# VectorE makes all low parts of the weights in the four feed-forward stages

## What was changed

For chunks of the four feed-forward stages (and the first chunk of the stage behind each) VectorE subtracts all 2048 columns and GpSimd none. GpSimd's counter of finished low parts then counts only the chunks in which it has a share, and the waits of SyncE and TensorE on it are renumbered or left out. Ahead of each feed-forward loop SyncE waits once until GpSimd has finished all its earlier chunks. GpSimd's loop over a feed-forward stage is gone; its loop for the experts is kept.

```diff
@@ -117,8 +117,23 @@
 RESID_OF = {"ffn1_0": 4 * NT, "diff": 5 * NT, "ffn2_0": 6 * NT, "ffn1_1": 7 * NT, "na": 8 * NT, "ffn2_1": 9 * NT}
 
 
+DVE_ONLY = ("ffn1_0", "ffn2_0", "ffn1_1", "ffn2_1")
+
+
+def pool_part(n):
+
+    return not any(START[name] <= n <= START[name] + dict(PHASES)[name] for name in DVE_ONLY)
+
+
+def pool_count(n):
+
+    return sum(pool_part(i) for i in range(n + 1))
+
+
 def lo_cut(n):
 
+    if not pool_part(n):
+        return CHUNK
     return LO_V + 128 if START["moe"] <= n < START["ffn1_0"] else LO_V
 
 
@@ -475,7 +490,8 @@
 
                     sp.wait_ge(hi_done, shifted(n - RAW + 1, it, 6))
                     sp.wait_ge(lo_v_done, shifted(n - RAW + 1, it, 6))
-                    sp.wait_ge(lo_p_done, shifted(n - RAW + 1, it, 6))
+                    if it is None or pool_part(n):
+                        sp.wait_ge(lo_p_done, shifted(pool_count(n - RAW), it, 6))
                 for part, src, k in parts:
                     sp.dma_start(view(raw[:, n % RAW, :], part, k), src).then_inc(raw_landed[n % RAW], 16)
 
@@ -519,6 +535,7 @@
 
                 load(n, gate_up(name, 0, 0, None))
                 load(n + 1, gate_up(name, 0, 4, None))
+                sp.wait_ge(lo_p_done, pool_count(n - 1))
                 with sp.Fori(0, (groups - 1) // 2) as it:
                     step(n + 2, 0, it)
                     step(n + 5, 1, it)
@@ -574,7 +591,8 @@
 
             def weights(n, it=None):
                 pe.wait_ge(lo_v_done, shifted(n + 1, it, 6))
-                pe.wait_ge(lo_p_done, shifted(n + 1, it, 6))
+                if pool_part(n):
+                    pe.wait_ge(lo_p_done, shifted(pool_count(n), it, 6))
 
             def turn_one(name, i):
 
@@ -2690,6 +2708,8 @@
 
             def lo_parts(n):
 
+                if not pool_part(n):
+                    return
                 pool.wait_ge(hi_done, n + 1)
                 for c0 in range(LO_V, CHUNK, 256):
                     c = slice(c0, c0 + 256)
@@ -2699,6 +2719,8 @@
 
             def lo(n, it=None):
 
+                if it is None and not pool_part(n):
+                    return
                 pool.wait_ge(hi_done, shifted(n + 1, it, 6))
                 pool.tensor_tensor(w_lo[:, n % SPLIT, lo_cut(n):CHUNK], raw[:, n % RAW, lo_cut(n):CHUNK],
                                    w_hi[:, n % SPLIT, lo_cut(n):CHUNK].bitcast(F32), ALU.subtract).then_inc(lo_p_done, 1)
@@ -2762,21 +2784,14 @@
                     link(pool.tensor_tensor(view, view, more, ALU.mult))
                 link(pool.tensor_tensor(view, view, gain_, ALU.mult))
 
-            def swiglu(name):
-                base, groups = START[name], FFN[name]
-                peel = name == "ffn2_1"
-
-                def splits(n, it=None):
-                    for k in range(2, 8 if it is not None else 5):
-                        if n + k < CHUNKS:
-                            lo(n + k, it)
-
+            def experts():
+                base = START["moe"]
                 split_through(base + 3)
-                with pool.Fori(0, (groups - 1) // 2 - peel) as it:
-                    splits(base + 2, it)
-                for g in range((groups - 1) // 2 * 2 - 2 * peel, groups - 1):
-                    splits(base + 2 + 3 * g)
-                ahead[0] = base + 3 * groups + 1
+                with pool.Fori(0, 15) as it:
+                    for k in range(4, 10):
+                        lo(base + k, it)
+                lo(base + 94)
+                lo(base + 95)
 
             pool.memset(zeros[:, :], 0.0).then_inc(zeros_ready, 1)
             pool.wait_ge(const_landed, 16)
@@ -2815,12 +2830,13 @@
             inverse_rms("cross")
             split_through(START["cross_out"] + 3)
             inverse_rms("moe")
-            swiglu("moe")
+            experts()
+            ahead[0] = START["moe"] + 3 * MOE_GROUPS + 1
             split_through(START["moe"] + 3 * MOE_GROUPS + 1)
             inverse_rms("final")
             split_through(START["moe"] + 3 * MOE_GROUPS + 2)
             final_and_next()
-            swiglu("ffn1_0")
+            ahead[0] = START["ffn1_0"] + 3 * FF_GROUPS + 1
             inverse_rms("ffn1_0_p", START["ffn1_0"] + 3 * FF_GROUPS + 1, True)
             inverse_rms("diff", START["ffn1_0"] + 3 * FF_GROUPS + 3)
             split_through(START["diff_in"] + 13)
@@ -2836,16 +2852,16 @@
             split_through(START["diff_out"] + 4)
             inverse_rms("diff_p", START["diff_out"] + 5, True)
             inverse_rms("ffn2_0")
-            swiglu("ffn2_0")
+            ahead[0] = START["ffn2_0"] + 3 * FF_GROUPS + 1
             inverse_rms("ffn2_0_p", START["ffn2_0"] + 3 * FF_GROUPS + 1, True)
             inverse_rms("ffn1_1")
-            swiglu("ffn1_1")
+            ahead[0] = START["ffn1_1"] + 3 * FF_GROUPS + 1
             inverse_rms("ffn1_1_p", START["ffn1_1"] + 3 * FF_GROUPS + 1, True)
             inverse_rms("na", START["ffn1_1"] + 3 * FF_GROUPS + 3)
             split_through(START["na_out"] + 4)
             inverse_rms("na_p", START["na_out"] + 5, True)
             inverse_rms("ffn2_1")
-            swiglu("ffn2_1")
+            ahead[0] = START["ffn2_1"] + 3 * FF_GROUPS + 1
             inverse_rms("ffn2_1_p")
 
 
```

## The computation

```python
D_MODEL, SEQ, D_FF = 1024, 256, 2816

def _swiglu(x, wg, wu, wd):
    return (jax.nn.silu(x @ wg) * (x @ wu)) @ wd

for i in range(2):
    g = norm_g[i]
    h = h + 0.5 * _rmsnorm(_swiglu(_rmsnorm(h, g[0]), ffn1_wg[i], ffn1_wu[i], ffn1_wd[i]), g[1])
    ...                                                # attention
    h = h + 0.5 * _rmsnorm(_swiglu(_rmsnorm(h, g[4]), ffn2_wg[i], ffn2_wu[i], ffn2_wd[i]), g[5])
```

## Where the time went without the edit

| | |
|---|---|
| median of 3 runs | 1589.22 us |
| profiled execution | 1590.02 us, span 1588.2 us |
| mean granted TensorE clock | 0.987 |
| busy: TensorE, VectorE, ScalarE, GpSimd | 1509.5, 918.0, 797.5, 869.5 us |
| GpSimd's low parts, in one piece (L2703) | 274 x 2790 ns = 761.9 us |
| GpSimd's low parts, in three pieces (L2696) | 30 x 925 ns = 27.0 us |
| VectorE's low parts (L1900) | 284 x 1841 ns = 520.8 us |
| chain that ended last | PE 81%, DVE 10%, issue 4%, ACT 3%, POOL 2% |

### Profiler output for the unedited kernel

How to read it: one execution, slowest core, us unless ns; L and a number is a source line. 1 busy time by engine, 2 the same in 40 slices (tenths; PEclk the granted TensorE clock), 3 DMA queues, 4 the chain that set the end, 5 groups by cost and what they waited for, 6 DMA issues and landing times.

```text
span 1588.2 us, 20876 instructions
## 1 busy us (share of the span) xinstructions
PE 1509.5 (95%) x7233; PEld 1228.3 (77%) x7237; DVE 918.0 (58%) x1044; ACT 797.5 (50%) x911; POOL 869.5 (55%) x438
## 2 busy tenths in 40 slices
PE   5989987999999999999998999999999999999998
PEld 4767776777777778888777788888888777888886
DVE  4473667999778763334667733356333675763333
ACT  4543445776767654444547544445444445454442
POOL 4445523666999855555633555556555562155553
PEclk9989998999999999999999999999999999999999
DMA  9531424999999965555532765556555562255540
GB/s 325 206 129 64 137 94 161 331 346 320 325 341 356 337 213 193 191 185 186 190 128 81 257 222 183 190 179 213 185 185 185 170 227 81 85 194 186 185 159 27
DMA packets 186088, 315.71 MB, mean 199 GB/s; under 512 B 14480, under 2 KB 105248, under 8 KB 185888
## 3 DMA queue, kind: packets, MB, share of 16 engines
q1 hardware_dynamic: 180064, 301.21, 55.3%
q10 hardware_dynamic: 5952, 13.52, 2.5%
HBM read 313.65 MB, written 1.05 MB: 198 GB/s over the span
## 4 chain that ended last, share of the span: by engine, by line
PE 81%; DVE 10%; issue 4%; ACT 3%; POOL 2%; DMA 0%; DVEq 0%; ACTq 0%; SPq 0%; POOLq 0%
PE psum L571 18%; PE psum L573 18%; PE psum L572 18%; PE psum L792 5%; PE psum L794 5%; PE psum L793 5%; DVE sb_w_lo L1900 4%; PE psum L1161 1%; PE psum L929 1%; PE psum L779 1%; ACT sb_w_hi L1471 1%; PE psum L931 1%; PE psum L930 1%; PE psum L617 1%; PE psum L1083 1%
## 5 line engine op out<-in xcount | busy, mean ns | idle before, releaser
L2703 POOL TENSOR_TENSOR sb_w_lo<-sb_raw,sb_w_hi 128x768 fp32r<-128x768 f32 (+1 forms) x274 | 761.9, 2790 | 584.2 <-ACT sb_w_hi L1471 584.1
L1900 DVE TENSOR_TENSOR sb_w_lo<-sb_raw,sb_w_hi 128x1280 fp32r<-128x1280 f32 (+1 forms) x284 | 520.8, 1841 | 324.9 <-ACT sb_w_hi L1471 324.2
L1471 ACT ACTIVATE sb_w_hi<-sb_raw 128x2048 fp32r<-128x2048 f32 x284 | 543.4, 1915 | 266.2 <-PE psum L573 125.4
L571 PE MATMUL psum<-sb_w_hi,sb_x_hi 128*128 128x512 f32 x1344 | 537.5, 400 | 11.5 <-DVE sb_w_lo L1900 5.0
L573 PE MATMUL psum<-sb_w_hi,sb_x_lo 128*128 128x512 f32 x1344 | 526.6, 392 | 0.0
L572 PE MATMUL psum<-sb_w_lo,sb_x_hi 128*128 128x512 f32 x1344 | 526.0, 391 | 0.0
L571 PEld LDWEIGHTS psum<-sb_w_hi,sb_x_hi 128*128 128x128 f32 x1344 | 254.1, 189 | 69.8 <-issue 9.3
L573 PEld LDWEIGHTS psum<-sb_w_hi,sb_x_lo 128*128 128x128 f32 x1344 | 253.6, 189 | 54.7
L572 PEld LDWEIGHTS psum<-sb_w_lo,sb_x_hi 128*128 128x128 f32 x1344 | 254.4, 189 | 49.4
L792 PE MATMUL psum<-sb_w_hi,sb_h_r 128*128 128x512 f32 x352 | 137.9, 392 | 0.4
L794 PE MATMUL psum<-sb_w_hi,sb_h_r 128*128 128x512 f32 x352 | 137.1, 389 | 0.0
(11 more groups left out here) (309 smaller groups left out, 1370.8 us busy)
## 6 DMA issues: line engine op xcount, KB each, us to landing
sb_raw<-ffn_wg SPq DMA_DIRECT2D x88, 512.0 KB, 3.7
sb_raw<-ffn_wu SPq DMA_DIRECT2D x88, 512.0 KB, 4.7
sb_raw<-ffn_wd SPq DMA_DIRECT2D x88, 512.0 KB, 4.1
sb_raw<-w_expert_gate SPq DMA_DIRECT2D x64, 512.0 KB, 3.9
sb_raw<-w_expert_up SPq DMA_DIRECT2D x64, 512.0 KB, 4.8
sb_raw<-w_expert_down SPq DMA_DIRECT2D x64, 512.0 KB, 4.3
sb_raw<-w_in SPq DMA_DIRECT2D x24, 512.0 KB, 10.9
sb_raw<-diff_w_in SPq DMA_DIRECT2D x24, 512.0 KB, 4.3
```

What stands on the lines that cost most here:

```text
L571: pe.matmul(bank, xh, wh, start=first, stop=False)
L1471: act.activation(w_hi[:, n % SPLIT, :], raw[:, n % RAW, :], ACT.Copy).then_inc(hi_done, 1)
L1900: dve.tensor_tensor(w_lo[:, n % SPLIT, 0:lo_cut(n)], raw[:, n % RAW, 0:lo_cut(n)], w_hi[:, n % SPLIT, 0:lo_cut(n)].bitcast(F32), ALU.subtr ...
L2703: pool.tensor_tensor(w_lo[:, n % SPLIT, lo_cut(n):CHUNK], raw[:, n % RAW, lo_cut(n):CHUNK], w_hi[:, n % SPLIT, lo_cut(n):CHUNK].bitcast(F3 ...
```

## Timing with the edit

Slower: a run takes 0.53% more time than it did.

The changed kernel took 1597.44 us (median of 5 runs, 1596.24 to 1599.45) against 1589.22 us before: a ratio of 1.0053, with a 95% interval of 1.0043 to 1.0064. It is slower by about 8.2 us, beyond the range that was given and beyond 0.2%.

A forecast was written before the change was run, and what follows sets the result against it. The prediction took TensorE to bound the four feed-forward stages, with VectorE's queue on the path only in the seams into them. Three seams at 0.65 us gave about +2 us: 1591.1 us, 80% range 1588.4 to 1593.6.

The forecast's parts named there:

- The bodies of the stages neither lose nor win: Inside feed-forward stages TensorE is the bound; faster splitting wins at most about 0.4 us per stretch, longer splits cost nothing behind matmuls.
- One long split takes about 2.2 us: VectorE's split of 2048 columns: 2.4 us at most by columns, 2.2 us after taking off some fixed cost.
- In a seam the split of the second chunk costs about 0.65 us: Seams into three feed-forward stages: split 0.75 us longer delays the transposes, about 0.1 us returns; about +2 us in all.
- the sum: Whole predicted change: three seams into feed-forward stages at 0.65 us each, about +2 us, under 0.2%.
- The second long split and the later residual: In each seam, they push the hidden product past its transposes: another 0.75 us or more per seam, about 1594 us.
- GpSimd without its share would disturb VectorE less: In each seam into a feed-forward stage, a VectorE sum no longer disturbed by GpSimd gives back about 0.1 us.
- VectorE stays far from full, none of its longer splits lies on the path in the stages, and the seams into the attentions are unchanged: VectorE's 76.75 us grow by some 25, off the path; seams into the attentions keep GpSimd's share.

## Afterwards

### Why the prediction was wrong

The kernel became slower by 8.2 us (1597.44 against 1589.22) because at the borders of the feed-forward stages VectorE's queue is the path, and the change put a 0.80 us longer split into it up to four times at each, once of these in the way of a small GpSimd operation on the path. With GpSimd's share given back in only the twelve chunks at the borders, and the other 122 chunks still split whole by VectorE, the kernel took 1590.28 us, a ratio of 1.0002 (0.9992 to 1.0011) to the kernel before.

- **The bodies of the stages neither lose nor win: right.** TensorE was busy for 150.00 of 150 us with 680 matmuls in the same stretch of the second stage, before and after, though VectorE rose from 53.68 to 75.53 us. That kernel with only the borders given back shows it as a time too; in the two stretches of its trace that hold all twelve chunks it took 0.05 us more than the kernel before, and the changed kernel 8.78 us more.
- **One long split takes about 2.2 us: right.** A split of 2048 columns took 2.20 us on the chain and 2.29 us by the trace, against 1.40 and 1.48 for 1280 columns.
- **In a seam the split of the second chunk costs about 0.65 us, three times about 2 us: right in mechanism, slightly short.** From the start of that split to the transposes behind it the second stage's seam took 3.58 us before and 4.32 us after, 0.74 us more, and the other two seams 0.72 and 0.73 us more: 2.2 us. TensorE's direct waits for the split were 2.3 us. This was the whole of the sum, and the sum was where it failed: this is a quarter of the loss.
- **The second long split and the later residual were put aside as an unlikely case, at 0.75 us a seam: this step failed.** It is what happened, in all three seams. Behind both splits VectorE's queue has the residual, and behind that hang the next norm and the first hidden product; TensorE waited 1.37 us for that product in each of the three seams, 4.1 us in all. There was no slack to take it up: before the change ScalarE's gate followed the table load behind the residual's square within 0.02 us, and the transposes the hidden product within 0.05 us. With the second and third chunk given back the kernel took 1592.51 us, TensorE's wait for the second chunk's split was gone, and 1.8 of the 4.1 us stayed; by the trace that won 4.5 us, 2.2 of them for the second chunk and 2.3 for the third, 0.77 us a seam. So the price was right, and putting it aside was the mistake.
- **GpSimd without its share would disturb VectorE less; that VectorE disturbs GpSimd was left out: an omission.** The rest of that wait comes from the split of the fourth chunk. GpSimd's small operation for the norm took 1.18 us and ended 0.05 us after VectorE's split, and ScalarE's gate waited 0.70 us for it; before it took 0.38 us, behind a shorter split, and the gate did not wait. With the fourth chunk alone given back it took 0.38 us again, the wait fell from 4.1 to 1.9 us, and the kernel took 1596.01 us. That time alone does not stand clear of the changed kernel's; by the trace the return won 2.1 us.
- **VectorE stays far from full, none of its longer splits lies on the path in the stages, and the seams into the attentions are unchanged: this step failed at the ends of the stages.** The range of whole chunks includes the first chunk behind a stage. VectorE splits it ahead of the last hidden product's low part, for which TensorE then waited 0.83 us at the end of three stages, 2.5 us in all. With only these three chunks given back the kernel took 1594.89 us; by the trace that won 2.1 us. A mean of half busy over a stage (75.53 of 150 us after the change) says nothing of its last group, in which no gate and up matmuls stand between the transposes and the down product.

The three waits add up to 8.9 us. Of the 8.78 us of loss in the trace, 2.2 are the split that the prediction counted, 2.3 the second split, 2.1 GpSimd's delayed operation and 2.1 the ends of the stages; the medians differ by 8.2 us.

### What to carry to other kernels

When work moves to an engine with time to spare, go through its queue at every border of a stage, operation by operation, and add each lengthened one to the chain that passes through it; the average load is a statement about the body. A chain through several engines that fits without slack before the change will show every added piece, and a case priced as a tail (here the second split of each seam) is to be checked in the rows for slack before it is called unlikely. Here the body could have been moved at no cost and no gain (1590.28 us), so moving the share was only worth considering chunk by chunk.

### What the runs showed of the hardware

The two engines take turns on their splits. Before the change GpSimd's 768 columns took 3.15 us when they started beside VectorE's 1.49 us split (745.80), and 1.85 us when they ran without one, in the seam into the second stage:

```profile
899.13 1.85 POOL L2703 TENSOR_TENSOR sb_w_lo<-sb_raw,sb_w_hi 128x768 fp32r<-128x768 f32 x1
```

The difference, 1.30 us, is nearly VectorE's split. The small operation above is the same: 128 x 1 values took 1.18 us behind VectorE's long split, and 0.38 us when only the tail of a short one was left. The Trainium skill, page "SBUF — State Buffer", section "SBUF: two separate sides", says that the port pair shared by VectorE and GpSimd is an exclusive lock held for a whole instruction, also for a VectorE operation with two inputs in SBUF against a GpSimd operation that reads there; the traces agree, with the numbers just given. So GpSimd's share had bought no parallel work in the body (3.15 us for a chunk split by both, against 2.29 us by VectorE alone), only a shorter instruction in VectorE's queue, and that is what the borders needed.

In the neighbourhood attention the granted clock differed between executions that do the same there. Before the change, from 1362 us on (each row a stretch of 2 us, with the busy time of each engine and PEclk as the share of full clock):

```profile
core 0: us, PE busy (x) PEld busy (x) DVE busy (x) ACT busy (x) POOL busy (x), PEclk, DMA share, GB/s
1362.00:1364.00 2.00, 0.84 (x8) 0.60 (x7) 1.58 (x8) 0.52 (x3) 0.00 (x0) 1.00 0.00 0
1364.00:1366.00 2.00, 1.91 (x13) 1.91 (x14) 2.00 (x3) 0.57 (x3) 0.00 (x0) 0.77 0.04 8
1366.00:1368.00 2.00, 2.00 (x12) 2.00 (x11) 1.09 (x3) 0.60 (x1) 0.00 (x0) 0.50 0.27 72
1368.00:1370.00 2.00, 2.00 (x17) 1.96 (x17) 0.35 (x2) 0.96 (x2) 0.00 (x0) 0.88 0.98 337
```

and after it, the same stretch of work:

```profile
1368.00:1370.00 2.00, 0.75 (x7) 0.52 (x6) 1.85 (x7) 0.88 (x3) 0.00 (x0) 1.00 0.00 0
1370.00:1372.00 2.00, 2.00 (x21) 2.00 (x20) 1.92 (x3) 0.81 (x3) 0.00 (x0) 1.00 0.00 0
```

TensorE was as idle ahead of it in both (busy for 0.76 of the 2 us up to 1364.09 us before, and for 0.75 of the 2 us up to 1369.74 us after), but only in the first did the clock fall to 0.50, the lower of its two levels (1.2 GHz), which cost that execution 1.65 us: the shift between the two traces is 5.65 us ahead of it (1364.09 and 1369.74) and 4.00 us behind (1395.14 and 1399.14). Of the six profiled executions three show this drop: that of the kernel before, and those with all twelve chunks or with the second and third chunk given back. Why it fell in these and not in the others isn't settled here: the code of that stretch is the same, but the change shifts it in time, and whether that bears on the clock is not shown. Spans of single executions should not be subtracted here without looking at that stretch.
